# Expert stage: 32x32 block transposes on VectorE in place of TensorE, with quarter-row gathers and reordered weight rows

## The chip, the cores and the metric

The kernel runs on one NeuronCore of a Trainium2 chip. The metric is the device time of one execution in microseconds (us). All data is float32. DVE is VectorE, ACT is ScalarE, POOL is GpSimd, PE is TensorE, SP is the engine that only issues transfers.

## The reference

One layer of a hybrid backbone over 640 tokens (128 of context, 512 latent) of 1024 channels: a token mixer (bidirectional mLSTM, Fourier and pooling branches, sigmoid gates, output projection) and then a hierarchical mixture of experts. Only the second half is touched here:

```
x   = LN1(alpha * x + gate1 * TokenMix(u))
u2  = x * (1 + scale2) + shift2
x   = LN2(alpha * x + gate2 * HierMoE(u2))

HierMoE: group = top1(softmax(u2 @ w_r1 + b_r1)) of 4
         expert = top2 of the 4 experts of that group, weights softmax * group probability
         y[t] = sum over the 2 experts e of  w[t,e] * ( silu(u2 @ up_a[e]) * (u2 @ up_b[e]) ) @ w_down[e]
w_up  [16, 1024, 2*512],  w_down [16, 512, 1024]
```

## The kernel before

The first 660 us or so compute the token mixer, the first layer norm, `u2` (stored to DRAM as `u2_rows`) and the routing. Routing gives each of the 1280 (token, expert) assignments a slot; the slots of an expert are padded to sub-tiles of 32 (`SUB`). With these inputs there are 48 sub-tiles, in 24 pairs, and every expert has 2 to 6 of them.

**Weights.** SP loads the 16 experts in order, each as 12 pieces of 512 KB (8 of `w_up`, 4 of `w_down`), in `load_expert` (line 637, the transfer at L647). Piece q holds 128 rows of 4 KB, row p of it going to partition p of `staged`. `staged` has room for two experts. Before it issues a piece, SP waits until the same piece of the expert before has landed, and from the third expert on until the same piece of the expert two before has been copied out of `staged` (L549). So at most 12 pieces are under way. ACT (L1020) and DVE (L1534) copy the pieces into `expert_w`, the one set of weights that TensorE reads: ACT pieces 0, 2, 4, 8, 10, DVE pieces 1, 3, 5, 6, 7, 9, 11. The up pieces of the next expert are copied during the last sub-tile of the present one, its down pieces during the first sub-tile of the next. Each copy waits until TensorE is done with the piece it overwrites.

**Rows.** For each pair POOL gathers 128 half rows of 2 KB (`gather`, L773) into `xg`; TensorE transposes them with 16 products by the identity (`transpose_rows`, L1936, 32 instructions a pair), ACT copies the result (L1043) to `xT`.

**A sub-tile** on TensorE (`sub_tile`): 32 up products of 32 tokens by 256 columns, four at a time side by side in the array (L1961, 64 instructions); the down products of the sub-tile before (L1946, 32 instructions); then a wait for the SwiGLU output of this one (`hid`), four products by the identity that transpose it (L1971, 8 instructions); and for the first of a pair the rows of the next pair. ACT takes the sigmoid (L1062), DVE multiplies twice (L1551, L1553), ACT copies the transposed `hid` to `hidT` (L1072) and evicts the down products (L1050), POOL scatters them to `y_slots` in DRAM (L795). A semaphore `late`, raised by DVE at the end of its sub-tile (L1564), holds back the up products of the next from their seventh piece on.

**After the experts** the last sub-tile's rows are stored by ACT (L1093), POOL gathers two rows per token (L817), TensorE weights and adds them (L1993), DVE and ACT do the second layer norm, SP stores the output (L673).

The order in each engine's program is written out by hand; nothing reorders it.

Of the kernel before, what the change touches and what calls it, by code (L numbers as in the profile page):

```python
# [10 lines left out]
I32 = mybir.dt.int32  # L11
ALU = mybir.AluOpType
# [43 lines left out]
def shape_constants():  # L56
# [23 lines left out]
    tok = 2 * (p[:, None] + P * np.arange(NT)[None, :])  # L80
    tiles = np.broadcast_to(np.arange(2 * MAXP + 1)[None, :], (P, 2 * MAXP + 1))
    starts = 2 * SUB * tiles
    full_subs = np.broadcast_to(np.r_[-1, SUB * np.arange(1, T // SUB)][None, :], (P, T // SUB))
    parts = [("ident", ident), ("mask_f", mask_f), ("mask_b", mask_b), ("tri", tri), ("iota", iota % (2 * SUB) - 2 * SUB), ("chan", chan),
             ("c128", c128), ("s128", s128), ("sel", sel), ("pri", pri), ("tok", tok), ("tiles", tiles), ("starts", starts), ("full_subs", full_subs), ("half", (p // (2 * SUB))[:, None]),
# [115 lines left out]
def backbone(nc, where, x_prompt, x_sample, c, state_C, state_n, state_m, c_ctx, ln_in_g, ln_in_b, w_mod, b_mod, w_in,  # L201
# [38 lines left out]
    with ExitStack() as ctx:  # L240
# [108 lines left out]
        xg = R_p[:, 0:BW]  # L349
        xT = R_p[:, BW:2 * BW].rearrange("p (i t) -> p i t", i=4)  # L350
        hid, sig_h, hidT = (R_p[:, 2 * BW + i * P:2 * BW + (i + 1) * P] for i in range(3))
        y_sb = [R_p[:, 3 * BW + i * 256:3 * BW + (i + 1) * 256] for i in range(2)]
# [3 lines left out]
        def rt(*shape):  # L356
# [10 lines left out]
        logits, ranks = rt(NT, 20), rt(NT, 20)  # L367
# [5 lines left out]
        e12, prod32 = (rt(2 * NT, NE) for _ in range(2))  # L373
# [8 lines left out]
        rt(2 * NT * MAXP)  # L382
        hot_place = rounded("hot_place", "R_h", hot_at, 2 * NT * P).rearrange("p (n t) -> p n t", n=2 * NT)
        hot_tile = rounded("hot_tile", "R_h", tile_at, 2 * NT * MAXP).rearrange("p (n t) -> p n t", n=2 * NT)
# [29 lines left out]
        pool_scratch = cols(1)  # L414
# [4 lines left out]
        tile_idx = sb("tile_idx", [P, MAXP + 2], I32)  # L419
        y_idx = sb("y_idx", [P, LAST + 1], I32)  # L420
        y_idx_now = [sb(f"y_idx_now_{i}", [P, 1], I32) for i in range(2)]
        idx_now = sb("idx_now", [P, 1], I32)
# [9 lines left out]
        reached = lat_flat[:, 0:2 * NT * (MAXP + 1)].rearrange("p (n t) -> p n t", n=2 * NT)  # L432
        sub_cmp = lat_flat[:, 2 * NT * (MAXP + 1):2 * NT * (MAXP + 1) + NE * (T // SUB)].rearrange("p (e m) -> p e m", e=NE)
        tile_cmp = R_s[:, 0:(LAST + 1) * NE].rearrange("p (j e) -> p j e", j=LAST + 1)
        sub_exp = R_s[:, (LAST + 1) * NE:(LAST + 1) * (NE + 1)]
        a_ = 2 * NT * (MAXP + 1) + NE * (T // SUB)
        hot_raw = R_s[:, 640:640 + 2 * NT * MAXP].rearrange("p (n t) -> p n t", n=2 * NT)
        change, pair_word, pair_cmp = (lat_flat[:, a_ + i * (LAST + 1):a_ + (i + 1) * (LAST + 1)] for i in range(3))
# [9 lines left out]
            "f_std", "fine_exp", "gathered", "gb_loaded", "hT_full",  # L448
# [7 lines left out]
            "wr_loaded", "out_half", "u2_half", "x1_ready", "x_back", "x_back_late", "x_loaded", "x_loaded1", "x_ready", "x_spilled", "xT_full",  # L456
# [107 lines left out]
        def _(sp):  # L564
# [113 lines left out]
        def _(pool):  # L678
# [87 lines left out]
            def gather(pair):  # L766

                if not isinstance(pair, int) or pair:
                    nc.gpsimd.tensor_copy(idx_now[:], tile_idx[:, bass.ds(pair, 1)] if not isinstance(pair, int)
                                          else tile_idx[:, pair:pair + 1]).then_inc(S["idx_col"], 1)  # L770
                pool.wait_ge(S["idx_col"], pair + 1)
                nc.gpsimd.tensor_tensor(pool_scratch, const("one"), const("one"), ALU.add)
# [6 lines left out]
            last_but_one = pool.value_load(plan[0:1, MAXP:MAXP + 1], min_val=NE // 2 - 2, max_val=MAXP - 2)  # L779

            was_read(pool, "slots")

            def next_gather(pair):
                pool.wait_ge(S["xT_full"], pair)
                pool.wait_ge(S["gathered"], 16 * pair)
                gather(pair)

            def store_rows(n, i):

                pool.wait_ge(S["y_ready"], n)  # L790
# [3 lines left out]
                nc.gpsimd.tensor_tensor(pool_scratch, const("one"), const("one"), ALU.add)  # L794
# [4 lines left out]
            next_gather(1)  # L799
            next_gather(2)  # L800
            store_rows(1, 0)
            with pool.Fori(1, last_but_one) as pair:
                next_gather(pair + 2)
                store_rows(2 * pair, 1)
                store_rows(2 * pair + 1, 0)
            for pair in (last_but_one, last):
                store_rows(2 * pair, 1)
                store_rows(2 * pair + 1, 0)
# [14 lines left out]
        def _(act):  # L823
# [220 lines left out]
            copy_rows(0)  # L1044

# [6 lines left out]
            def sub_tile(pair, i, word, first=False, last=False):  # L1052
# [55 lines left out]
        def _(dve):  # L1108
# [353 lines left out]
            def for_both(a):  # L1462
# [16 lines left out]
            ch(tt(reached, const("starts")[:, 0:MAXP + 1].rearrange("p (a t) -> p a t", a=1).to_broadcast([P, 2 * NT, MAXP + 1]),  # L1479
                  sl.rearrange("p (n a) -> p n a", a=1).to_broadcast([P, 2 * NT, MAXP + 1]), ALU.is_le))  # L1480
            ch(nc.vector.tensor_reduce(my_tile, reached, AX.X, ALU.add), wait=False)
            ch(tt(hot_raw, reached[:, :, 0:MAXP], reached[:, :, 1:MAXP + 1], ALU.subtract))
            ch(stt(my_place, my_tile, -2.0 * SUB, sl, ALU.mult, ALU.add), wait=False)
            tt(hot_tile.rearrange("p (s j) t -> p s j t", s=2), hot_raw.rearrange("p (s j) t -> p s j t", s=2),
               const("tok").rearrange("p (s j a) -> p s j a", s=1, a=1).to_broadcast([P, 2, NT, MAXP]), ALU.mult).then_inc(S["onehots"], 1)
            dve.wait_ge(S["dve_chain"], ch.n)
            for n_ in range(2 * NT):
                ts(hot_place[:, n_], const("iota"), my_place[:, n_:n_ + 1], None, ALU.is_equal).then_inc(S["onehots"], 1)
            ch(nc.vector.tensor_copy(tile_idx[:, MAXP:], const("half").to_broadcast([P, 2])), wait=False)
# [3 lines left out]
            ts(idx_now[:], bank(1)[:, 0:1], const("half"), None, ALU.add).then_inc(S["idx_col"], 1)  # L1493
            release(ts(tile_idx[:, 0:MAXP], bank(1)[:, 0:MAXP], const("half"), None, ALU.add), "slots")
# [20 lines left out]
            stt(plan[:, 0:MAXP], change[0:1, 0:LAST:2], 64.0, word, ALU.mult, ALU.add).then_inc(S["plan_ready"], 1)  # L1515

# [24 lines left out]
            def sub_tile(pair, i, word, first=False, last=False):  # L1541
# [68 lines left out]
        def _(pe):  # L1610
# [312 lines left out]
            for n_ in range(2 * NT):  # L1923
                pe.wait_ge(S["onehots"], 1 + n_ + 1)
                i = mm(bank(1)[:, 0:MAXP], hot_place[:, n_], hot_tile[:, n_], start=(n_ == 0), stop=(n_ == 2 * NT - 1))
# [5 lines left out]
            def transpose_rows(pair):  # L1931
                pe.wait_ge(S["gathered"], 16 * (pair + 1))
                for k in range(4):
                    for g in range(4):
                        at = k * P + SUB * g
                        i = mm(ps[SUB * g:SUB * (g + 1), 4, k * P:(k + 1) * P], xg[:, at:at + SUB], ident, start=True, stop=True)  # L1936
                i.then_inc(S["xT_full"], 1)
            tr(bank(6)[:, 0:P], ident, ident).then_inc(S["down_step"], KF)
            transpose_rows(0)

            def down_product(s):
# [78 lines left out]
```

## Time and profile before

| | us |
|---|---|
| median of 3 runs | 1017.48 |
| lowest, highest | 1016.16, 1019.41 |
| the profiled execution | 1015.79 |
| its span | 1014.0 |
| PE busy (share of the span) | 906.7 (89%) |
| DVE busy | 427.2 (42%) |
| ACT busy | 336.4 (33%) |
| POOL busy | 206.7 (20%) |

The span is what the profiler recorded; the execution's own time is 1.79 us longer. The busy time of TensorE counts overlapping products as modelled by the profiler, so it isn't TensorE at its peak. The rows that matter are shown below: the chain of waits (what released what, followed back from the end), stretches of the span with the busy time of each engine and the DMA engines, and the transfers.

### The profile page before, as it was taken

What the parts mean: (1) busy time and instruction counts of PE and PEld (TensorE: products, weight loads), DVE (VectorE), ACT (ScalarE), POOL (GpSimd) and SP (SyncE); (2) the same over time, 40 slices, a digit from 0 to 9 for tenths busy, and PEclk for the clock granted to TensorE, in tenths of its full rate; (3) what the DMA queues carried; (4) which work ended last, traced back from release to release, by engine and by line L of the source; (5) the groups of instructions that cost most, each with busy time, mean ns of one, the idle gap of its engine ahead of it and who ended that gap; (6) DMA issues with size and microseconds to landing.
All of it is one profiled execution on the core that took longest, in us unless ns stands there. A gap on an engine that the chain in (4) does not pass through costs nothing.

```text
span 1014.0 us, 22190 instructions
## 1 busy us (share of the span) xinstructions
PE 906.7 (89%) x8753; PEld 652.5 (64%) x8753; DVE 427.2 (42%) x858; ACT 336.4 (33%) x594; POOL 206.7 (20%) x295
## 2 busy tenths in 40 slices
PE   1799979999999999998999999659999999999953
PEld 0398768856777777776676778536656656665521
DVE  3633832002452556453132697644244432144318
ACT  1433302113253424323021410335254543344415
POOL 2276700000100000000000030013334433343240
PEclk9999979899999999999999998669999999999977
DMA  9968554432120302142020811799799999699462
GB/s 312 402 215 305 207 210 174 181 124 83 21 84 1 125 1 83 42 166 83 0 83 1 311 43 42 274 407 408 291 367 411 410 410 392 251 385 410 153 217 104
DMA packets 63946, 207.56 MB, mean 205 GB/s; under 512 B 7550, under 2 KB 7940, under 8 KB 60828
## 3 DMA queue, kind: packets, MB, share of 16 engines
q1 hardware_dynamic: 51536, 175.55, 45.5%
q0 software_dynamic: 8592, 26.39, 7.2%
q10 hardware_dynamic: 3772, 5.00, 1.5%
q8 instruction: 29, 0.48, 0.2%
q14 instruction: 17, 0.14, 0.0%
HBM read 186.96 MB, written 19.96 MB: 204 GB/s over the span
## 4 chain that ended last, share of the span: by engine, by line
PE 70%; DVE 10%; ACT 6%; DMA 5%; POOL 3%; issue 3%; SPq 1%; ACTq 0%; DVEq 0%; POOLq 0%
PE ps L1699 24%; PE ps L1961 15%; PE ps L1946 6%; PE ps L1616 6%; PE ps L1685 3%; DMA ring<-in_w_mod 2%; PE ps L1936 2%; PE ps L1816 2%; ACT expert_w L1020 2%; PE ps L1753 1%; DVE R_x L1235 1%; DMA R_p<-u_rows,idx_now 1%; ACT w_hi L862 1%; POOL R_x L722 1%; PE ps L1993 1%
## 5 line engine op out<-in xcount | busy, mean ns | idle before, releaser
L1961 PE MATMUL ps<-expert_w,R_p 128*32 128x256 f32 x3072 | 175.6, 381 | 0.9 <-ACT R_p L1043 0.7
L1961 PEld LDWEIGHTS ps<-expert_w,R_p 128*32 128x32 f32 x3072 | 99.3, 110 | 59.9 <-issue 1.9
L1699 PE MATMUL ps<-w_hi,uT_hi 128*128 128x512 f32 x320 | 133.5, 417 | 4.4 <-ACT R_x L959 2.4
L1699 PE MATMUL ps<-w_lo,uT_hi 128*128 128x512 f32 x320 | 127.0, 397 | 0.0
L1190 DVE TENSOR_TENSOR w_lo<-ring,w_hi 128x1024 fp32r<-128x1024 f32 x52 | 66.5, 1305 | 126.3 <-ACT w_hi L862 125.5
L1946 PE MATMUL ps<-expert_w,R_p 128*32 128x256 f32 x1536 | 91.7, 379 | 0.5 <-ACT R_p L1072 0.5
L1020 ACT COPY expert_w<-staged 128x1024 f32 (+1 forms) x87 | 85.5, 1044 | 19.1 <-PE ps L1961 7.5
L1534 DVE COPY expert_w<-staged 128x1024 f32 x105 | 69.5, 692 | 43.3 <-PE ps L1961 25.7
L1551 DVE TENSOR_TENSOR R_p<-R_p,ps 128x128 f32<-128x128 f32 x48 | 13.8, 288 | 146.4 <-ACT R_p L1062 146.4
L1699 PEld LDWEIGHTS ps<-w_hi,uT_hi 128*128 128x128 f32 x320 | 60.6, 189 | 20.9 <-issue 4.0
L1946 PEld LDWEIGHTS ps<-expert_w,R_p 128*32 128x32 f32 x1536 | 50.1, 110 | 33.3 <-ACT R_p L1072 0.8
L1699 PEld LDWEIGHTS ps<-w_lo,uT_hi 128*128 128x128 f32 x320 | 60.6, 189 | 14.3
L1699 PE MATMUL ps<-w_hi,uT_lo_a 128*128 128x512 f32 x160 | 63.9, 399 | 0.0
L862 ACT CAST w_hi<-ring 128x1024 fp32r<-128x1024 f32 x52 | 53.4, 1054 | 30.0 <-PE ps L1699 15.8
L1699 PE MATMUL ps<-w_hi,uT_lo_b 128*128 128x512 f32 x160 | 62.8, 392 | 0.0
L959 ACT ACTIVATE R_x<-ps 128x512 f32<-128x512 f32 x30 | 17.9, 597 | 117.0 <-PE ps L1699 116.9
L1685 PE MATMUL ps<-uT_hi,w_hi 128*128 128x320 f32 x192 | 46.6, 325 | 8.4 <-DVE w_lo L1190 8.4
L795 POOL DMA_INDIRECT y_slots<-R_p,y_idx_now x47 | 51.9, 1104 | 8.6 <-issue 5.8
L1279 DVE TENSOR_TENSOR R_x<-R_x,ps 128x512 f32<-128x512 f32 x20 | 13.8, 688 | 88.9 <-PE ps L1616 88.6
L1062 ACT ACTIVATE R_p<-ps 128x128 f32<-128x128 f32 x48 | 13.3, 276 | 100.6 <-PE ps L1961 100.6
L1685 PE MATMUL ps<-uT_hi,w_lo 128*128 128x320 f32 x192 | 44.7, 315 | 0.0
L1685 PEld LDWEIGHTS ps<-uT_hi,w_hi 128*128 128x128 f32 x192 | 33.2, 197 | 17.7 <-issue 17.7
(349 smaller groups left out, 1436.3 us busy)
## 6 DMA issues: line engine op xcount, KB each, us to landing
staged<-in_w_up SPq DMA_DIRECT2D x128, 512.0 KB, 10.6
staged<-in_w_down SPq DMA_DIRECT2D x64, 512.0 KB, 11.8
ring<-in_w_in SPq DMA_DIRECT2D x11, 2048.0 KB, 8.4
R_d<-in_w_mod SPq DMA_DIRECT2D x13, 1024.0 KB, 5.6
ring<-in_w_mod SPq DMA_DIRECT2D x8, 1024.0 KB, 21.1
y_slots<-R_s ACTq DMA_DIRECT2D x1, 4608.0 KB, 18.7
ring<-in_w_out SPq DMA_DIRECT2D x2, 2048.0 KB, 8.0
R_p<-in_w_mod SPq DMA_DIRECT2D x3, 1024.0 KB, 8.1
```

Source lines behind the costliest of these rows:

```text
L795: nc.gpsimd.indirect_dma_start(out=y_slots.rearrange("s (g n) -> (s g) n", g=4), out_offset=bass.IndirectOffsetOnAxis(ap=y_idx_now[i][:, 0 ...
L862: nc.scalar.copy(split_weights(name)[0][:, 2 * q:2 * q + 2], weights(name)[:, 2 * q:2 * q + 2]).then_inc(S["w_hi_done"], 1)
L1020: nc.scalar.copy(expert_w[:, q], src).then_inc(S[copied_by[q][0]], 1)
L1190: tt(lo[:, at], weights(name)[:, at], hi[:, at].bitcast(F32), ALU.subtract).then_inc(S["w_split"], 1)
L1534: nc.vector.tensor_copy(expert_w[:, q], src).then_inc(S[copied_by[q][0]], 1)
L1616: i = mm(out, lhs(k), rhs(k), start=(k == 0), stop=(k == n - 1))
L1685: i = mm(bank(gbank((part, c_, s)))[:, 0:HALF], (hi, lo)[a][:, k, c_ * P:(c_ + 1) * P], uT_parts(k)[b][:, half_cols(s)], start=(k == 0 and ...
L1699: i = mm(out, parts(k)[a][:, tok(j)], w[b][:, k], start=(k == 0 and a + b == 0), stop=(k == KD - 1 and b == 1))
L1816: i = mm(ps[:, b0 + h // 2, (h % 2) * HE:(h % 2) * HE + HE], lhs(h), rhs(h), start=True, stop=True)
L1936: i = mm(ps[SUB * g:SUB * (g + 1), 4, k * P:(k + 1) * P], xg[:, at:at + SUB], ident, start=True, stop=True)
L1946: i = mm(ps[SUB * g:SUB * (g + 1), 2, 0:256], hidT[:, SUB * k:SUB * (k + 1)], down_w[:, k, 256 * g:256 * (g + 1)], start=(k == 0), stop=(k ...
L1961: m = mm(ps[SUB * g:SUB * (g + 1), 0, 0:256].rearrange("p (h n) -> p h n", h=2), xT[:, k % 4, at:at + SUB], up_w[:, k, :, P * g:P * (g + 1 ...
```

## The change

The gather takes quarter rows (1 KB) for one sub-tile instead of half rows for a pair, into one of two buffers `xg[i]`. DVE transposes it in 32x32 blocks into `xT[i]`, and transposes `hid` into `hidT[i]`; TensorE's products by the identity and ACT's two copies of their results are gone. A block transpose leaves channel 256*g + 32*k + c of a token on partition 32*g + c, so weight piece k must hold rows 256*g + 32*k + c there. `load_expert` is changed to load them in that order: each piece is now four blocks of 32 adjacent rows, the blocks 256 rows (for `w_down` 128 rows) apart. The up products alternate between banks 0 and 1, the down products wait for the eviction of those before, and ACT copies the down pieces before that eviction. The routing makes its index lists per sub-tile instead of per pair.

```diff
             def load_expert(e):
-                up = w_up[0, e].rearrange("(k p) n -> p k n", p=P)
-                down = w_down[0, e].rearrange("(k p) n -> p k n", p=P)
+                up = w_up[0, e].rearrange("(a k i) n -> k a i n", a=4, i=SUB)
+                down = w_down[0, e].rearrange("(a k i) n -> k a i n", a=4, i=SUB)
...
-                    src = up[:, q:q + 1, :] if q < KD else down[:, q - KD:q - KD + 1, :]
-                    sp.dma_start(staged[:, e % 2, q:q + 1], src).then_inc(piece_loaded[q], 16)
+                    sp.dma_start(staged[:, e % 2, q], up[q] if q < KD else down[q - KD]).then_inc(piece_loaded[q], 16)

 # POOL
-            def gather(pair):
...
-                nc.gpsimd.indirect_dma_start(out=xg, out_offset=None, in_=u2_rows.rearrange("t (h n) -> (t h) n", h=2),
-                                             in_offset=bass.IndirectOffsetOnAxis(ap=idx_now[:, 0:1], axis=0)
-                                             ).then_inc(S["gathered"], 16)
-            gather(0)
+            def gather(n, i):
...
+                nc.gpsimd.indirect_dma_start(out=xg[i], out_offset=None, in_=u2_rows.rearrange("t (a n) -> (t a) n", a=4),
+                                             in_offset=bass.IndirectOffsetOnAxis(ap=idx_now[i][:, 0:1], axis=0)
+                                             ).then_inc(S[f"gathered{i}"], 16)
+            gather(0, 0)
+            gather(1, 1)
...
+            def next_gather(n, i):
+                pool.wait_ge(S["xT_ready"], n - 1)
+                gather(n, i)
...
+            for n in range(2, 5):
+                next_gather(n, n % 2)
             store_rows(1, 0)
...
+            with pool.Fori(1, last) as pair:
+                for i in range(2):
+                    next_gather(2 * pair + 3 + i, 1 - i)
+                    store_rows(2 * pair + i, 1 - i)

 # ACT
-            def copy_rows(pair):
-                act.wait_ge(S["xT_full"], pair + 1)
-                nc.scalar.copy(xT.rearrange("p i t -> p (i t)"), bank(4)).then_inc(S["xT_ready"], 1)
...
-                nc.scalar.activation(sig_h, bank(0)[:, 0:P], ACT.Sigmoid).then_inc(S["sig_done"], 1)
-                if i == 1 and not last:
-                    copy_rows(pair + 1)
+                nc.scalar.activation(sig_h[i], bank(i)[:, 0:P], ACT.Sigmoid).then_inc(S["sig_done"], 1)
                 if not first:
-                    evict(s - 1, 1 - i, pair, "y_ready")
                     with act.If((word & (16 if i else 64)) > 0):
                         for q in copies["down_by_act"]:
                             copy_piece(q, e, s)
                     act.end_ifs()
-                act.wait_ge(S["hT_full"], s + 1)
-                nc.scalar.copy(hidT, bank(6)[:, 0:P]).then_inc(S["hidT_ready"], 1)
+                    evict(s - 1, 1 - i, pair, "y_ready")

 # DVE
+            def transpose_rows(n, i, pair):
+                dve.wait_ge(S[f"gathered{i}"], 16 * pair + 16)
+                nc.vector.transpose(xT[i], xg[i]).then_inc(S["xT_ready"], 1)
+            transpose_rows(0, 0, 0)
...
+                if not last:
+                    transpose_rows(s + 1, 1 - i, pair + i)
                 dve.wait_ge(S["sig_done"], s + 1)
-                nc.vector.tensor_tensor(hid, sig_h, bank(0)[:, 0:P], ALU.mult).then_inc(S["silu_done"], 1)
+                nc.vector.tensor_tensor(hid, sig_h[i], bank(i)[:, 0:P], ALU.mult).then_inc(S["silu_done"], 1)
                 dve.wait_ge(S["silu_done"], s + 1)
-                nc.vector.tensor_tensor(hid, hid, bank(0)[:, P:2 * P], ALU.mult).then_inc(S["hid_ready"], 1)
+                nc.vector.tensor_tensor(hid, hid, bank(i)[:, P:2 * P], ALU.mult).then_inc(S["hid_ready"], 1)
+                dve.wait_ge(S["hid_ready"], s + 1)
+                nc.vector.transpose(hidT[i], hid).then_inc(S["hidT_ready"], 1)

 # PE
-            def transpose_rows(pair):
...
-            def down_product(s):
+            def down_product(s, i):
                 pe.wait_ge(S["hidT_ready"], s + 1)
+                if not isinstance(s, int) or s:
+                    pe.wait_ge(S["y_ready"], s + 1)
...
                 s = 2 * pair + i
-                if i == 0:
-                    pe.wait_ge(S["xT_ready"], pair + 1)
+                pe.wait_ge(S["xT_ready"], s + 1)
+                if not first or i:
+                    pe.wait_ge(S["sig_done"], s)
...
-                pe.wait_ge(S["hid_ready"], s + 1)
-                for g in range(4):
-                    m = mm(ps[SUB * g:SUB * (g + 1), 6, 0:P], hid[:, SUB * g:SUB * (g + 1)], ident, start=True, stop=True)
-                m.then_inc(S["hT_full"], 1)
-                if i == 0 and not last:
-                    transpose_rows(pair + 1)
```

## Rows read from the trace of the kernel before

**Rows 1.** The page, section 4: chain that ended last, shares of the span

```profile
PE 70%; DVE 10%; ACT 6%; DMA 5%; POOL 3%; issue 3%; SPq 1%; ACTq 0%; DVEq 0%; POOLq 0%
```

**Rows 2.** Chain of waits, one pair of sub-tiles; start us, us, what

```profile
692.58 3.45 PE ps L1961 x64
696.03 1.73 PE ps L1946 x32
697.76 0.22 PE ps L1971 x8
697.98 3.45 PE ps L1961 x64
701.43 1.73 PE ps L1946 x32
703.15 0.22 PE ps L1971 x8
703.37 0.87 PE ps L1936 x32
```

**Rows 3.** Chain of waits, start of the expert stage

```profile
672.62 6.94 DMA R_p<-u_rows,idx_now
...
680.69 3.45 PE ps L1961 x64
```

**Rows 4.** Stretch 745 to 800: us, busy PE PEld DVE ACT POOL, PEclk, DMA share, GB/s

```profile
745.00:800.00 55.00, 52.93 (x1066) 33.28 (x1061) 23.68 (x56) 28.56 (x51) 23.77 (x39) 1.00 1.03 409
```

**Rows 5.** DMA queues, 745 to 800: packets, MB, share of 16 engines

```profile
q1 hardware_dynamic: 5487, 19.97, 90.6%
q0 software_dynamic: 832, 2.49, 11.9%
```

**Rows 6.** The page, section 6: transfers, KB each, median us to landing

```profile
staged<-in_w_up SPq DMA_DIRECT2D x128, 512.0 KB, 10.6
staged<-in_w_down SPq DMA_DIRECT2D x64, 512.0 KB, 11.8
y_slots<-R_s ACTq DMA_DIRECT2D x1, 4608.0 KB, 18.7
```

**Rows 7.** The page, section 3: the queue of ACT's transfers, whole span

```profile
q10 hardware_dynamic: 3772, 5.00, 1.5%
```

**Rows 8.** Timeline of ACT: some of its thirteen transfers; L831 issues six

```profile
1.20 0.58 ACTq L831 DMA_DIRECT2D small<-in_c_ctx  x1
...
2.12 0.31 ACTq L831 DMA_DIRECT2D small<-in_ln_a_g  x1
...
967.14 1.83 ACTq L1093 DMA_DIRECT2D y_slots<-R_p  x4
```

**Rows 9.** Timeline of SP: first weight pieces, and the first of expert 5

```profile
639.62 2.59 SPq L647 DMA_DIRECT2D staged<-in_w_up  x5
...
735.70 4.94 SPq L647 DMA_DIRECT2D staged<-in_w_up  x8
```

**Rows 10.** Timeline of ACT: it copies the first pieces of expert 9

```profile
821.30 2.94 ACT L1020 COPY expert_w<-staged 128x1024 f32 x3
```

**Rows 11.** DVE groups, 600 to 1014: busy us, mean ns, idle before

```profile
L1534 DVE COPY expert_w<-staged 128x1024 f32 x105 | 69.5, 692 | 43.3 <-PE ps L1961 25.7 <-PE ps L1946 9.5 <-issue 5.8
L1551 DVE TENSOR_TENSOR R_p<-R_p,ps 128x128 f32<-128x128 f32 x48 | 13.8, 288 | 146.4 <-ACT R_p L1062 146.4
```

**Rows 12.** Timeline: the first up products, and the end of the stage

```profile
672.43 4.57 PE L1961 MATMUL ps<-expert_w,R_p 128*32 128x256 f32 x64 [0.71 <-ACT R_p L1043]
...
966.57 0.37 ACT L1050 COPY R_p<-ps 128x256 f32<-128x256 f32 x1 [2.13 <-PE ps L1946]
```

**Rows 13.** Stretches: beginning of the loads, a pause in them, the tail

```profile
660.00:680.00 20.00, 10.04 (x131) 6.46 (x135) 10.24 (x49) 8.79 (x13) 2.61 (x5) 0.64 1.03 407
...
727.00:736.00 9.00, 9.00 (x188) 5.69 (x180) 2.28 (x6) 2.93 (x8) 4.70 (x9) 1.00 0.17 55
...
967.00:1014.00 47.00, 19.40 (x40) 8.31 (x40) 25.29 (x25) 15.50 (x31) 9.65 (x11) 0.76 0.46 171
```

More of the change, by code:

```diff
@@ L79, in shape_constants @@
     pri = np.broadcast_to(np.arange(NG, 0, -1)[None, :], (P, NG))
[L80 removed]
+    tok = 4 * (p[:, None] + P * np.arange(NT)[None, :])
     tiles = np.broadcast_to(np.arange(2 * MAXP + 1)[None, :], (P, 2 * MAXP + 1))
[L82 removed]
+    starts = SUB * tiles
     full_subs = np.broadcast_to(np.r_[-1, SUB * np.arange(1, T // SUB)][None, :], (P, T // SUB))
[L84 to L85 removed]
+    parts = [("ident", ident), ("mask_f", mask_f), ("mask_b", mask_b), ("tri", tri), ("iota", iota % SUB - SUB), ("chan", chan),
+             ("c128", c128), ("s128", s128), ("sel", sel), ("pri", pri), ("tok", tok), ("tiles", tiles), ("starts", starts), ("full_subs", full_subs), ("group", (p // SUB)[:, None]),
              ("quarter", (4 * (p % SUB) + p // SUB - 4 * SUB)[:, None]),
@@ L348, in backbone, with moe_buffers @@
         down_w = expert_w[:, KD:]
[L349 to L352, printed above, removed]
+        def moe_buffers(at, n, count=2):
+            return [R_p[:, at + i * n:at + (i + 1) * n] for i in range(count)]
+        xg, xT, y_sb = (moe_buffers(i * BW, 256) for i in range(3))
+        sig_h, hidT = (moe_buffers(3 * BW + i * 256, P) for i in range(2))
+        hid = R_p[:, 4 * BW:4 * BW + P]
         rt_at = [0]
@@ L372, in backbone @@
         place = rt(NT, NE)
-        e12, prod32 = (rt(2 * NT, NE) for _ in range(2))
+        e12 = rt(2 * NT, NE)
+        prod32 = R_s[:, 512:512 + 2 * NT * NE].rearrange("p (n e) -> p n e", n=2 * NT)
         fine_val, chosen = rt(2 * NT), rt(NE)
@@ L776, in _ @@
-            gather(0)
+            def gather(n, i):
+                if not isinstance(n, int) or n >= 2:
+                    nc.gpsimd.tensor_copy(idx_now[i][:], tile_idx[:, bass.ds(n, 1)] if not isinstance(n, int)
+                                          else tile_idx[:, n:n + 1]).then_inc(S["idx_col"], 1)
+                pool.wait_ge(S["idx_col"], n + 1)
+                nc.gpsimd.tensor_tensor(pool_scratch[:, i:i + 1], const("one"), const("one"), ALU.add)
+                nc.gpsimd.indirect_dma_start(out=xg[i], out_offset=None, in_=u2_rows.rearrange("t (a n) -> (t a) n", a=4),
+                                             in_offset=bass.IndirectOffsetOnAxis(ap=idx_now[i][:, 0:1], axis=0)
+                                             ).then_inc(S[f"gathered{i}"], 16)
@@ L793, in store_rows @@
                 pool.wait_ge(S["y_idx_col"], n)
-                nc.gpsimd.tensor_tensor(pool_scratch, const("one"), const("one"), ALU.add)
+                nc.gpsimd.tensor_tensor(pool_scratch[:, 0:1], const("one"), const("one"), ALU.add)
                 nc.gpsimd.indirect_dma_start(out=y_slots.rearrange("s (g n) -> (s g) n", g=4),
@@ L797, in store_rows @@
                                              in_=y_sb[i], in_offset=None).then_inc(S[f"y_stored{i}"], 16)
-            next_gather(1)
-            next_gather(2)
+            for n in range(2, 5):
+                next_gather(n, n % 2)
             store_rows(1, 0)
[L802 to L808, printed above, removed]
+            with pool.Fori(1, last) as pair:
+                for i in range(2):
+                    next_gather(2 * pair + 3 + i, 1 - i)
+                    store_rows(2 * pair + i, 1 - i)
+            for i in range(2):
+                store_rows(2 * last + i, 1 - i)
+            pool.wait_ge(S["gathered0"], 16 * last + 32)
             pool.wait_ge(S["y_stored0"], 16 * last + 32)
@@ L1477, in _ @@
             sl = slot.rearrange("p s j -> p (s j)")
[L1479 to L1483, printed above, removed]
@@ new lines, in _ @@
+            ch(nc.vector.tensor_reduce(my_tile, reached, AX.X, ALU.add))
+            by_token = reached.rearrange("p (s j) t -> p s j t", s=2)
+            ch(tt(by_token, by_token, const("tok").rearrange("p (s j a) -> p s j a", s=1, a=1).to_broadcast([P, 2, NT, LAST + 1]), ALU.mult),
+               wait=False)
+            ch(stt(my_place, my_tile, -float(SUB), sl, ALU.mult, ALU.add))
+            tt(hot_tile, reached[:, :, 0:LAST], reached[:, :, 1:LAST + 1], ALU.subtract).then_inc(S["onehots"], 1)
@@ L1487, in _ @@
             for n_ in range(2 * NT):
                 ts(hot_place[:, n_], const("iota"), my_place[:, n_:n_ + 1], None, ALU.is_equal).then_inc(S["onehots"], 1)
-            ch(nc.vector.tensor_copy(tile_idx[:, MAXP:], const("half").to_broadcast([P, 2])), wait=False)
+            ch(nc.vector.tensor_copy(tile_idx[:, LAST:], const("group").to_broadcast([P, 2])), wait=False)
             ch(ts(y_idx[:], const("tiles")[:, 0:LAST + 1], 4.0 * SUB, const("quarter"), ALU.mult, ALU.add), wait=False)
             take(dve, "slots")
-            ts(idx_now[:], bank(1)[:, 0:1], const("half"), None, ALU.add).then_inc(S["idx_col"], 1)
@@ L1494, in _ @@
-            release(ts(tile_idx[:, 0:MAXP], bank(1)[:, 0:MAXP], const("half"), None, ALU.add), "slots")
+            for i in range(2):
+                ts(idx_now[i][:], bank(1)[:, i:i + 1], const("group"), None, ALU.add).then_inc(S["idx_col"], 1)
+            release(ts(tile_idx[:, 0:LAST], bank(1)[:, 0:LAST], const("group"), None, ALU.add), "slots")
             was_read(dve, "slots")
@@ L1982, in _ @@
             for i in range(2):
-                sub_tile(last, i, last=True)
-            down_product(2 * last + 1)
+                sub_tile(last, i)
+            pe.wait_ge(S["late"], 2 * last + 2)
+            down_product(2 * last + 1, 1)
             pe.wait_ge(S["diag_ready"], 2 * NT)
```

63 lines of the change are left out of this document (21 added, 42 removed).

## The prediction, made before the changed kernel was run

> **What bounds the kernel now.** I read the chain of waits first. TensorE holds 70% of it, DMA 5% [rows 1]. In the expert stage one pair of sub-tiles is a chain of TensorE alone: up 3.45, down 1.73, transposed `hid` 0.22, once more the same, then 0.87 for the rows of the next pair, 11.67 us in all [rows 2]. Then I read the stretches and the queues. The reader is to see that the DMA engines stand right behind TensorE: from 745 to 800 they are busy all the time and move 409 GB/s, 90.6% of it weight pieces and 11.9% gathers and scatters (the shares may overlap) [rows 4, 5]. Only where an expert has many sub-tiles do they pause, as from 727 to 736 at a share of 0.17 [rows 13]. So there are two limits within some per cent of one another, and a change is read against both: what it takes from TensorE, and what it does to the weight loads.
>
> **What the change takes from TensorE.** Per pair 0.22 + 0.22 + 0.87 = 1.31 us leave the chain [rows 2]; over 24 pairs 31.4 us. At the start the second sub-tile waits 6.94 us for the second gather and begins at 680.69 [rows 3]. The first two gathers are now issued together and need no matrix product, so it could begin near 674.3; 6.4 us more. The startup product itself stays as it is.
>
> **What it adds to DVE, ACT and POOL.** The two block transposes aren't in this trace. Per partition they handle 256 and 128 elements. The low bound is the copy's rate, 692 ns for 1024, hence 0.17 and 0.09 us; the high bound is four times the 288 ns of the 128-element product, that is 1.15 and 1.15 us; I take 0.4 and 0.3, near the product's time, since size and engine match it best [rows 11]. Either way it is small: DVE idles 146.4 us, 3 us a sub-tile, waiting for the sigmoid before L1551 [rows 11], and the transposed `hid` is only needed after the next 3.45 us of up products. What queues behind them is DVE's copies of pieces 6 and 7 and the flag `late`; they cost something only at the 15 changes of expert, at most the 2.3 us of the high bound each, 34 us; I take 0 to 1 us each. ACT loses two copies and gains nothing. POOL issues 48 gathers instead of 24; it was busy 23.77 of 55 us [rows 4], and one more gather of some 1.5 us every second sub-tile leaves room. Gathered bytes don't change. TensorE gets a wait of its own: the down products wait for ACT's eviction of the ones before, which ACT now does after its copies of down pieces, and the next up products queue behind. The eviction is due only after 3.45 us of up products; ACT's two copies there and the eviction, 2.0 and 0.4, fit in, so I price it at nothing.
>
> **What it does to the weight loads.** This term decides. A piece was 128 rows of 4 KB, the outermost count of the transfer 128 on both sides. Now the source is 4 blocks of 32 rows, which can't be walked as one row count, while the destination remains 128 partitions. Is such a transfer still dealt out over 16 DMA engines? The queue of ACT lets me count how transfers are dealt. Its 3772 packets [rows 7] contain the data packets of thirteen transfers: 128 rows of constants, 38 rows in the six small transfers of L831 (8, 8, 4, 2, 8, 8 rows), 1024 for the gate columns, 2304 of 2 KB for the 4608 KB [rows 6], and 4 x 32 for L1093 [rows 8]: 3622. The remaining 150 are exactly 16 for each of the seven transfers with 32 or more rows (112) and 8, 8, 4, 2, 8, 8 for the six others (38). So each transfer ends with one closing packet per engine, and the number of engines goes by the outermost rows. A four-row transfer gets four. No row shows one whose two sides differ in their outermost count, as 4 and 128 do here; I take it that the smaller governs, because each engine needs a whole share of both sides.
>
> The price by rows: 16 engines move 410 GB/s, so a piece of 524,288 bytes takes 1.28 us and one engine moves 25.6 GB/s [rows 4]. The bounds are 16 engines, 1.28 us, and 4 engines, 5.11 us a piece. I take the 4 engines and the same four each time, since every transfer is dealt from the same end. 192 pieces [rows 6] are then 192 x 5.11 = 982 us. They begin at 639.6 [rows 9]; add 2 us until data flows. Gathers and scatters, still 128 rows, use all 16 engines; their share is 11.9% of 55 us for 9.4 sub-tiles, 0.70 us an engine per sub-tile [rows 5], for 47 sub-tiles 33 us, and the last stores of `u2` some 2 us. These come on top, because the four engines have no idle time. The last piece lands at 639.6 + 2 + 982 + 35 = 1659.
>
> The Trainium skill, page DMA: Bandwidth & Descriptors, section Why a DMA increments its semaphore by 16 and not by 1, says that the microcode looks at the slowest dimension of each access pattern and takes the largest number of engines up to 16 that divides both sizes. By this rule the count is 4 here, and the page adds that on SP's queue it is always the lowest-numbered ones. By that rule the sum is the one just made; had the 128 rows alone counted, it would be the first rival's. The trace agrees as far as it goes, by the 150 closing packets [rows 7], and shows nothing on which engines they are.
>
> **From the last piece to the end.** At that moment DVE waits for piece 11 of the last expert. Its copy takes 0.7 us [rows 11], with the waits around it 1.5. It then raises `late`, and TensorE has left: a quarter of an up product 0.86, down 1.73, up 3.45, down 1.73, down 1.73 [rows 2], together 9.5. TensorE will have been mostly idle before; in such a stretch its granted clock was 0.64, between its two levels of 1.2 and 2.4 GHz [rows 13], and its first 64 products took 4.57 instead of 3.45 [rows 12, 2]. At half clock throughout it would be 19; I take 13.5. So the last eviction begins at 1659 + 1.5 + 13.5 = 1674. From there to the end it was 1014.0 - 966.57 = 47.4 [rows 12], which nothing in the change shortens. The span is 1721.5, the profiled execution's time 1.8 more, 1723, and the median of before is 1.7 above its profiled execution. I forecast 1723. The 31 + 6 us saved on TensorE vanish: its 48 x 5.18 = 249 us now lie inside 1020 us of loading.
>
> **The rivals.**
> *A, the pieces still run on 16 engines.* It would be so if the 128 destination rows alone set the deal, or if successive transfers took different fours (12 are under way at a time). For it: every 128-row load ran at 409 GB/s [rows 4]. Against it: the four-row transfer with its four closing packets [rows 7]. Then TensorE's gain counts as far as DMA lets it. An expert costs DMA 12 x 1.28 = 15.4 us plus 0.70 per sub-tile for three, 17.1 to 17.5, while one of two sub-tiles needs TensorE for 10.4 only. Loads 0 to 4 were continuous until 727 [rows 13], and the next began at 735.70 [rows 9]. Freed earlier by TensorE, that one can begin at 727 at best. ACT copied expert 9 at 821.30 [rows 10], after five more loads. With 5 x 17.1 = 85.5 and its last pieces some 4 us behind, it would be 808: a gain of 13. The remaining 24 sub-tiles bring 24 x 0.65 = 15.7. Together 29, hence 1017.5 - 29, roughly 990 (983 to 1004 with the bounds of DVE). This is the case on the other side, not slower than before. It decides from fourteen engines a piece on: the end is 641.6 + 192 x 20.46/k + 35 + 62.5 for k engines, and with fewer than fourteen that lies above 1014.
>
> *B, 16 engines, and DVE's new work delays the copies at every change of expert.* With the high bound, 15 x 2.3 = 34 against 29 gained: 1022. For it, the position of the transposes ahead of pieces 6 and 7. Against it, the small sizes [rows 11]. With half the high bound it would be 1005, a small gain.
>
> *C, eight engines.* If the deal goes by another divisor, a piece takes 2.56 us: 641.6 + 491 + 35 + 62.5 = 1230, and 1232 executed. Nothing speaks for eight but that it lies between.
>
> **Chances.** Forecast 0.81; A 0.13; B 0.03; C 0.03. Within the forecast the uncertain terms are the engine's rate (q1's 19.97 MB at 90.6% of 16 x 55 us are 25.0 GB/s, and so up to 23 us more [rows 5]), the overlap of the gathers (0 to 35 us), and the tail (10 us either way): 1675 to 1770. I widen this to 1640 to 1800, as a shape never seen here may run slower or less evenly; that leaves out 0.19 or so, the other cases. Such a kernel's measurement can't tell less than 0.3% from no change. Slower by over 0.3%: forecast, C and a third of B, 0.85; faster: nearly all of A and half of B, 0.13; within 0.3%: 0.02.
>
> **What the changed profile would show.** The stage's DMA rate near 105 GB/s at a DMA share of 0.26 to 0.3. Queue q1's packets fewer by 192 x 12 = 2304, with 4 closing packets a piece instead of 16. A median from issue to landing near 60 us for `staged` instead of 10.6 and 11.8, since 12 pieces wait in line. TensorE busy about a quarter of the stage, at a lower clock. DVE and ACT waiting for `staged` in the chain, and DMA holding over half of it. No L1936 or L1971 group; the two transposes on DVE at 0.2 to 0.6 us each. The last piece lands 62 us before the end of the span. The prediction is wrong if the stage runs at 400 GB/s: then A holds, the chain is TensorE's, and each pair takes near 10.36 us wherever loads keep up. If the rate lies between 150 and 350, the engines were dealt otherwise than by four.

## The result and the profile after

The changed kernel takes 1707.86 us (median, 1706.9 to 1710.49); the kernel before, on the same chip, 1016.82. The ratio is 1.679, 95% interval 1.676 to 1.682. The forecast was 1723, the range 1640 to 1800.

The page of the changed kernel, sections 3 (queue: packets, MB, share of 16 engines) and 4 (the chain of waits, shares of the span), and two stretches of the same length within the stage (us, busy PE PEld DVE ACT POOL, PEclk, DMA share, GB/s):

```profile
q1 hardware_dynamic: 49232, 175.54, 26.7%
q0 software_dynamic: 9024, 26.52, 4.6%
...
SPq 57%; PE 29%; DVE 4%; DMA 3%; ACT 2%; issue 2%; POOL 2%; ACTq 0%; DVEq 0%; POOLq 0%
SPq L646 56%; PE ps L1698 16%; PE ps L1615 4%; PE ps L1684 2%; DMA staged<-in_w_down 2%; DMA ring<-in_w_mod 1%; PE ps L1815 1%; PE ps L1752 1%; ACT w_hi L859 1%; DVE R_x L1223 1%; POOL R_x L721 1%; PE ps L1983 1%; POOL R_x L720 1%; PE ps L1635 1%; PE ps L1885 0%
```

```profile
700.00:1000.00 300.00, 114.25 (x1488) 54.60 (x1488) 45.77 (x127) 37.47 (x60) 42.90 (x93) 0.66 0.29 114
1300.00:1600.00 300.00, 101.08 (x1344) 48.45 (x1344) 41.38 (x104) 32.07 (x50) 39.06 (x84) 0.65 0.29 113
```

What the reader is to see: where TensorE held 70% of the chain [rows 1], SP's weight transfers (L646) now hold 56% of it. In the stage the DMA engines move 113 GB/s at a share of 0.29, against 409 at 1.03 [rows 4]; the two stretches are alike, so this is a steady limit and no hiccup. The bytes of q1 are those of before (175.54 MB against 175.55), but its packets are fewer: 51,536 on the page before, 49,232 now, 2304 less. That is 192 pieces x 12: each weight transfer ends with 4 closing packets, not 16.

Queue q1 alone in the changed kernel, 700 to 1600 (packets, MB, share of 16 engines):

```profile
q1 hardware_dynamic: 22870, 90.84, 24.8%
```

24.8% of sixteen engines is 99% of four. 90.84 MB in 24.8% of 16 x 900 us is 25.4 GB/s for an engine at work, against 25.0 before [rows 5]. An engine is as fast as it was; only a quarter as many are at work.

SP's weight transfers in the changed kernel, with the time SP spent on each (ns, min/median/max), and two of the waits (us in total, times, longest):

```profile
L646 SPq DMA_DIRECT2D staged<-in_w_up x128: 526/5042/11919, 641.4 to 1600.0; - x128
L646 SPq DMA_DIRECT2D staged<-in_w_down x64: 526/4799/10835, 668.9 to 1621.1; - x64
```

```profile
DVE expert_w L1529 <- DMA staged<-in_w_up: 447.6, 62, 9.9
ACT expert_w L1017 <- DMA staged<-in_w_up: 315.1, 40, 9.3
```

DVE and ACT now wait for the up pieces for 447.6 and 315.1 us. The median of 5.04 us is close to the price of a piece on four engines, 5.11 in the prediction: once a few are under way, SP can't hand over a piece faster than one is moved.

The stage's end in the changed kernel's timeline (start us, us, engine, line, operation, idle before and its releaser):

```profile
1636.44 0.69 DVE L1529 COPY expert_w<-staged 128x1024 f32 x1 [7.94 <-DMA staged<-in_w_down]
1643.15 1.04 ACT L1017 COPY expert_w<-staged 128x1024 f32 x1 [12.53 <-DMA staged<-in_w_down]
...
1648.20 0.69 DVE L1529 COPY expert_w<-staged 128x1024 f32 x1 [11.06 <-DMA staged<-in_w_down]
...
1648.97 1.94 PE L1956 MATMUL ps<-expert_w,R_p 128*32 128x256 f32 x16 [16.82 <-DVE small L1563]
...
1661.29 0.37 ACT L1042 COPY R_p<-ps 128x256 f32<-128x256 f32 x1 [2.21 <-PE ps L1940]
```

DVE copies the last piece as it lands; TensorE, held by `late`, has waited 16.82 us for it. The last eviction starts 13.1 us later, and the span ends 47.4 us after that, the same 47.4 as before [rows 12].

DVE's new operations, in the groups of the changed kernel:

```profile
L1509 DVE STREAM_TRANSPOSE R_p<-R_p 128x256 f32<-128x256 f32 x48 | 21.3, 443 | 19.8 <-issue 17.1 <-DMA R_p<-u_rows,idx_now 2.2
L1552 DVE STREAM_TRANSPOSE R_p<-R_p 128x128 f32<-128x128 f32 x48 | 14.9, 311 | 1.7
```

### The profile page after: what moved, and what is told of

It reads as the page before. It is cut to its first block, busy times and chain, and to the rows that moved or that the text cites. A ratio compares the mean times of both kernels' runs of the same rounds, so it can differ in the third digit from the quotient of the medians.

```text
span 1708.7 us, 19993 instructions
## 1 busy us (share of the span) xinstructions
PE 970.2 (57%) x7602; PEld 640.0 (37%) x7602; DVE 464.6 (27%) x955; ACT 318.4 (19%) x522; POOL 224.9 (13%) x369
## 3 DMA queue, kind: packets, MB, share of 16 engines
q1 hardware_dynamic: 49232, 175.54, 26.7%
## 4 chain that ended last, share of the span: by engine, by line
SPq 57%; PE 29%; DVE 4%; DMA 3%; ACT 2%; issue 2%; POOL 2%; ACTq 0%; DVEq 0%; POOLq 0%
SPq L646 56%; PE ps L1698 16%; PE ps L1615 4%; PE ps L1684 2%; DMA staged<-in_w_down 2%; DMA ring<-in_w_mod 1%; PE ps L1815 1%; PE ps L1752 1%; ACT w_hi L859 1%; DVE R_x L1223 1%; POOL R_x L721 1%; PE ps L1983 1%; POOL R_x L720 1%; PE ps L1635 1%; PE ps L1885 0%
## 5 line engine op out<-in xcount | busy, mean ns | idle before, releaser
L1956 PE MATMUL ps<-expert_w,R_p 128*32 128x256 f32 x3072 | 241.0, 472 | 646.8 <-DVE R_p L1509 347.7
L1956 PEld LDWEIGHTS ps<-expert_w,R_p 128*32 128x32 f32 x3072 | 105.9, 132 | 765.7 <-DVE R_p L1509 356.3
L1529 DVE COPY expert_w<-staged 128x1024 f32 x105 | 72.9, 694 | 721.8 <-DMA staged<-in_w_up 447.6
L1017 ACT COPY expert_w<-staged 128x1024 f32 (+1 forms) x87 | 90.6, 1045 | 516.4 <-DMA staged<-in_w_up 315.1
L1940 PE MATMUL ps<-expert_w,R_p 128*32 128x256 f32 x1536 | 121.1, 470 | 0.7 <-ACT R_p L1042 0.7
L768 POOL COPY idx_now<-tile_idx 128x1 int32 (+1 forms) x47 | 8.6, 183 | 577.2 <-DVE R_p L1509 577.2
L1940 PEld LDWEIGHTS ps<-expert_w,R_p 128*32 128x32 f32 x1536 | 60.0, 141 | 62.7 <-issue 42.8
L772 POOL DMA_INDIRECT R_p<-u_rows,idx_now x49 | 48.8, 996 | 14.6 <-issue 13.6
L792 POOL DMA_INDIRECT y_slots<-R_p,y_idx_now x47 | 48.3, 1028 | 12.4 <-issue 10.7
L788 POOL COPY y_idx_now<-y_idx 128x1 int32 (+1 forms) x47 | 8.8, 187 | 250.0 <-ACT R_p L1042 249.9
```

What stands on the lines that cost most here:

```text
L772: nc.gpsimd.indirect_dma_start(out=xg[i], out_offset=None, in_=u2_rows.rearrange("t (a n) -> (t a) n", a=4), in_offset=bass.IndirectOffset ...
L792: nc.gpsimd.indirect_dma_start(out=y_slots.rearrange("s (g n) -> (s g) n", g=4), out_offset=bass.IndirectOffsetOnAxis(ap=y_idx_now[i][:, 0 ...
L1017: nc.scalar.copy(expert_w[:, q], src).then_inc(S[copied_by[q][0]], 1)
L1529: nc.vector.tensor_copy(expert_w[:, q], src).then_inc(S[copied_by[q][0]], 1)
L1940: m = mm(ps[SUB * g:SUB * (g + 1), 2, 0:256], hidT[i][:, SUB * k:SUB * (k + 1)], down_w[:, k, 256 * g:256 * (g + 1)], start=(k == 0), stop ...
L1956: m = mm(ps[SUB * g:SUB * (g + 1), i, 0:256].rearrange("p (h n) -> p h n", h=2), xT[i][:, SUB * k:SUB * (k + 1)], up_w[:, k, :, P * g:P * ...
```

## Experiments

My theory: the transfer's outermost count of 4 puts it on four DMA engines, and this alone makes the slowdown. The rivals: the new waits, gathers or transposes cost the time; or reading scattered blocks is slow in itself. All expectations below were written before the runs. Where an expectation gives packet times, they are means over the 4 KB weight packets of the trace (medians for 159).

**1. Rows in their old order.** The changed kernel; the channels meet the wrong weight rows.

```diff
-                up = w_up[0, e].rearrange("(a k i) n -> k a i n", a=4, i=SUB)
-                down = w_down[0, e].rearrange("(a k i) n -> k a i n", a=4, i=SUB)
+                up = w_up[0, e].rearrange("(k p) n -> p k n", p=P)
+                down = w_down[0, e].rearrange("(k p) n -> p k n", p=P)
...
-                    sp.dma_start(staged[:, e % 2, q], up[q] if q < KD else down[q - KD]).then_inc(piece_loaded[q], 16)
+                    src = up[:, q:q + 1, :] if q < KD else down[:, q - KD:q - KD + 1, :]
+                    sp.dma_start(staged[:, e % 2, q:q + 1], src).then_inc(piece_loaded[q], 16)
```

> The changed kernel with the weight rows loaded as before (128 adjacent rows a piece, 128 rows on both sides); all else of the change stays. It multiplies channels by the wrong weight rows; only its time counts. Theory (the transfer's four blocks put it on four DMA engines): the loads go back to 16 engines and some 409 GB/s, and the time is rival A's, 990 (983 to 1004). Rival (the new waits and DVE's transposes cost the time, or the smaller gathers do): it stays far above 1017, near 1700 if they carry all of it.

Measured 985.45 us, ratio 0.969 (0.966 to 0.972). All of the slowdown is gone and a gain of 31 us has come out: rival A, 990 forecast. Two views of this variant, the chain (start us, us, what) and the stretch 745 to 800:

```profile
693.89 3.45 PE ps L1957 x64
697.34 1.73 PE ps L1941 x32
699.07 3.45 PE ps L1957 x64
702.52 1.73 PE ps L1941 x32
...
758.88 17.50 DMA staged<-in_w_up
```

```profile
745.00:800.00 55.00, 53.64 (x995) 36.78 (x988) 32.19 (x80) 26.77 (x42) 33.17 (x61) 1.00 1.03 407
```

A pair takes 10.36 us instead of 11.67 [rows 2], the 1.31 us of the transposes and nothing else. But the chain now also runs through the weight loads, at 407 GB/s: the second limit that stood behind TensorE has come to the front. It reaches TensorE by way of DVE, whose program puts three copies of the next expert's pieces ahead of the row transpose. Timeline of the same variant:

```profile
809.74 0.69 DVE L1530 COPY expert_w<-staged 128x1024 f32 x1 [2.15 <-DMA staged<-in_w_up]
...
810.84 6.05 PE L1957 MATMUL ps<-expert_w,R_p 128*32 128x256 f32 x64 [6.17 <-DVE R_p L1510]
```

After the start there are three such waits, 7.8 us in all. No run puts the transpose ahead of the copies.

**2. The new load alone.** The kernel before with the changed `load_expert` and nothing more; wrong weight rows.

> The kernel before with nothing changed but the order in which weight rows are loaded (four blocks of 32 rows a piece). It too multiplies by the wrong rows. Theory: 1708 within 10, as the changed kernel, with DMA near 113 GB/s: the load alone makes the slowdown, and what the rest of the change saves is hidden under it. Rival (the slowdown needs the new gathers or transposes): near 1017.

Measured 1711.08, ratio 1.683 (1.678 to 1.688), within the 10 us of the theory. One edit of the source pattern carries the whole loss, and everything else in the change, 31 us of it good, is hidden under the loads (1711 with the old expert stage, 1708 with the new).

**3 and 4. The number of blocks.** `a=16, i=8` and `a=8, i=16` in the changed kernel, wrong rows again.

> The changed kernel with each piece cut into 16 blocks of 8 adjacent rows instead of 4 of 32 (wrong rows again). Theory (the outermost count of the source, 16, sets the number of engines): 16 engines, the time of the variant with the rows in order, near 990. Rival (reading from scattered blocks is what is slow, by DRAM or by descriptors): slower than or as slow as four blocks, 1700 or more.

> The changed kernel with 8 blocks of 16 rows a piece (wrong rows again). Theory: 8 engines, 205 GB/s of weights, 2.56 us a piece: 641.6 + 491 + 35 + 60 = 1228, give or take 15. Rival (scattered blocks are slow whatever their number): near 1700; rival (only a count below eight is penalised): near 990.

Stretch 745 to 800 of the variant with 8 blocks, then of the one with 16:

```profile
745.00:800.00 55.00, 33.63 (x544) 17.73 (x548) 15.43 (x42) 12.99 (x22) 17.47 (x36) 0.81 0.55 220
```

```profile
745.00:800.00 55.00, 36.54 (x580) 19.72 (x576) 19.01 (x47) 14.30 (x22) 17.87 (x35) 0.84 1.03 276
```

Queue q1 on the two pages, in the same order:

```profile
q1 hardware_dynamic: 50000, 175.55, 37.3%
```

```profile
q1 hardware_dynamic: 51536, 175.55, 51.3%
```

Eight blocks: 1236.8 us (forecast 1228 within 15), DMA share 0.55. Four, eight and sixteen blocks give shares of 0.29, 0.55 and 1.03, gathers included, and the packets say it exactly: 51,536 with 16 closing packets a transfer, 192 x 8 fewer with eight blocks, 192 x 12 fewer with four. The engines in use follow the block count. The rival "scattered blocks are slow whatever their number" falls. Sixteen blocks: all engines busy, but only 276 GB/s, and 1051.54 to 1121.22 over four executions, median 1098 (the profiled one took 1083.68). Neither expectation held: the count of engines is right, and something else slows them.

**5. Another order of channels.** A whole version of the change: piece k holds row 8p+k (`w_down`: 4p+k) on partition p, 128 rows at one pitch, and DVE transposes with a stride.

```diff
-                up = w_up[0, e].rearrange("(a k i) n -> k a i n", a=4, i=SUB)
-                down = w_down[0, e].rearrange("(a k i) n -> k a i n", a=4, i=SUB)
+                up = w_up[0, e].rearrange("(p k) n -> k p n", p=P)
+                down = w_down[0, e].rearrange("(p k) n -> k p n", p=P)
...
-                nc.vector.transpose(xT[i], xg[i])
+                nc.vector.transpose(xT[i].rearrange("p (k t) -> p k t", k=KD), xg[i].rearrange("p (c k) -> p k c", k=KD))
...
-                nc.vector.transpose(hidT[i], hid)
+                nc.vector.transpose(hidT[i].rearrange("p (k t) -> p k t", k=KF), hid.rearrange("p (c k) -> p k c", k=KF))
```

> A whole version of the change with another order of channels: DVE's two transposes read every eighth (rows) and every fourth (hid) column, so that partition p needs weight rows 8p+k (w_down: 4p+k) for piece k, and the source counts 128 rows at a pitch of 32 KB (16 KB) instead of 4 blocks. Theory A (engines are dealt by the outermost count alone): 16 engines, about 985, DVE's transposes as before. Theory B (from the run with 16 blocks, which had all 16 engines busy and its packets at 243 ns instead of 163: sixteen engines that read 256 KB apart slow one another): here too an engine's rows begin 256 KB after its neighbour's, so 1050 to 1120. I hold B somewhat likelier, 60 to 40.

Measured 985.24, ratio 0.970 (0.968 to 0.973), so A; I had held B likelier. Here too each eight partitions' rows begin 256 KB after those of the eight before, and 745 to 800 ran at 408 GB/s, so that spacing isn't what ails the sixteen blocks. Groups of DVE in this version:

```profile
L1509 DVE STREAM_TRANSPOSE R_p<-R_p 128x256 f32<-128x256 f32 x48 | 31.4, 654 | 15.8 <-issue 13.1 <-DMA R_p<-u_rows,idx_now 2.7
L1552 DVE STREAM_TRANSPOSE R_p<-R_p 128x128 f32<-128x128 f32 x48 | 20.7, 430 | 1.7
```

The strided read makes the transposes 0.21 and 0.12 us longer (443 and 311 ns unstrided) and costs no time that shows: DVE has room.

**6. Four transfers a pair of pieces.** The change's own order, each transfer 32 partitions x 2 rows; a whole version too.

```diff
+                up = w_up[0, e].rearrange("(a k i) n -> a i k n", a=4, i=SUB)
+                down = w_down[0, e].rearrange("(a k i) n -> a i k n", a=4, i=SUB)
...
+                    for a in range(4):
+                        src = up[a][:, q:q + 2] if q < KD else down[a][:, q - KD:q - KD + 2]
+                        sp.dma_start(staged[SUB * a:SUB * (a + 1), e % 2, q:q + 2], src).then_inc(piece_loaded[q], 16)
```

> A whole version of the change with its order of rows, but each pair of pieces loaded by four transfers of 32 partitions x 2 rows of 4 KB (256 KB each, 24 an expert instead of 12); copies wait for all four. Theory (engines by the outermost count, 32 on both sides, so 16; engines 8 KB apart in DRAM): back to some 400 GB/s and 985 to 990; a pair of pieces must be whole before its first copy, 1 to 3 us at the changes of expert. Rival 1 (sixteen engines that write into 32 partitions share too little of the memory's width): half the rate, and some 1200. Rival 2 (24 issues of 0.4 us an expert on SP hold it back): not at 15 us an expert, since they take 9.6.

Measured 1168.97 (1136.8 to 1173.08), near the 1200 of rival 1. All engines are busy, which rules out rival 2, but they move only 246 GB/s:

```profile
745.00:800.00 55.00, 38.36 (x620) 20.27 (x612) 17.39 (x44) 14.70 (x23) 17.57 (x36) 0.84 1.04 246
```

**7 and 8. Reading side or writing side?** In the first, experiment 6's transfers read from rows 32 KB apart (`"(a i s k) n -> a i k s n"`); in the second, experiment 3's sixteen blocks lie nearer together (`"(m a s i) n -> m s a i n"`).

> Transfers of 32 partitions x 2 rows of 4 KB as in the variant with block transfers (1169 us, packets 275 ns), but the source rows of one transfer lie 32 KB (w_down: 16 KB) apart over 1 MB, as in the strided variant (985 us, 164 ns), instead of side by side in 128 KB. The rows within a partition are permuted, so only the time counts. Theory D (DRAM: engines that read within few neighbouring 32 KB regions, or all at the same place within theirs, slow one another): fast, 985 to 1000. Theory S (sixteen engines that write into only 32 partitions at a time slow one another): slow, 1130 to 1180, packets near 275 ns. I give S 55, D 45.

> The variant with 16 blocks of 8 rows (1098 us, packets 243 ns), with the blocks of one piece 64 KB apart instead of 256 KB (w_down 128 KB); wrong rows again. Theory D (DRAM: what matters is where sixteen engines read at once): blocks that spread over every 32 KB region of 1 MB are read fast, so 985 to 1000. Theory S (a source counted in two dimensions deals eight neighbouring partitions to each engine, and engines that write into the same 32 partitions slow one another, wherever they read): slow as with 256 KB, 1050 to 1120, packets near 243 ns. I give S 55, D 45.

The first (its transposes are the strided ones of experiment 5): 1174.93 (ratio 1.156, 1.153 to 1.159), 244 GB/s in 745 to 800. Spreading what it reads over 1 MB changes nothing, which points to the side where the transfers write, 32 partitions at a time; no run varies that side alone. Their smaller size isn't the cause: experiment 9's transfers are 256 KB too, but cover 128 partitions, and in slices of 745 to 800 they ran at up to 413 GB/s. The second: two executions, 1044.39 and 1122.21, the same spread as with the blocks 256 KB apart. That speaks against the reading side as well, but the spread of some 70 us between executions of one kernel is as large as any difference. Its profiled execution, the one of 1044.39, moved 324 GB/s, not 276. Why 16 blocks of 8 partitions run unevenly stays open.

**9. Half the weight bytes.** Experiment 1 with `w = 1024 if e < 2 else 512` columns of each weight row loaded; the stale half makes the results wrong, the compute instructions are all there.

> The variant with the rows in order, but from the third expert on only the first half of each weight row is loaded (2 KB descriptors), so the results are not the reference's; every compute instruction stays. It takes away the limit by the weight loads. Theory: what TensorE alone gains is 31.4 + 6.4 = 38 us, so 979 or up to 3 lower, against 985 with whole loads: DMA held back 6 to 9 us. Rival (the loads hold back nothing; the stage is TensorE's and the copies' throughout): 985 as with whole loads.

Measured 972.21, ratio 0.958 (0.955 to 0.961). Against experiment 5 on the same chip (985.24, whole loads) the loads hold back 13 us, where I had 6 to 9. The timeline of TensorE shows the last up products of this variant (first fence) and of experiment 1 (second):

```profile
917.05 3.64 PE L1958 MATMUL ps<-expert_w,R_p 128*32 128x256 f32 x64
```

```profile
928.46 3.64 PE L1957 MATMUL ps<-expert_w,R_p 128*32 128x256 f32 x64
```

The second up products began at 678.74 and 678.14. With half the bytes the 46 sub-tiles between take 5.18 us each, exactly up plus down: between these two points TensorE never waits, not even at a change of expert. With whole loads they take 5.44, before 6.04 (680.51 to 958.40).

**10 and 11. A better load.** Experiment 5's version with two neighbouring pieces in one transfer, so that a descriptor is an 8 KB run, and the same version again beside it.

```diff
-                    sp.dma_start(staged[:, e % 2, q], up[q] if q < KD else down[q - KD]).then_inc(piece_loaded[q], 16)
+                    src = up[:, q:q + 2] if q < KD else down[:, q - KD:q - KD + 2]
+                    sp.dma_start(staged[:, e % 2, q:q + 2], src).then_inc(piece_loaded[q], 16)
```

> The strided version (985.2) with two neighbouring pieces in one transfer of 1 MB, so that each descriptor is an 8 KB run; six transfers an expert instead of twelve. Where loads are the limit (13 us of the time, by the run with half the bytes), theory: an 8 KB packet took 309 ns against 2 x 159 in the trace of before, 2.8% less, so 16 x 15.4 x 0.028 = 7 us less transfer time, of which 1 to 4 reach the end: 981 to 984. Rival (pairs must be whole before the first copy and both freed before the next load, one more piece of 1.28 us at each of 14 changes): 985 to 995.

> The strided version once more, beside the one above and in five rounds, to compare the two on one chip: 985 within 2.

Measured 983.05 (ratio 0.966, 0.965 to 0.968) and 986.02 (0.969, 0.967 to 0.971). As forecast, but the intervals touch; a gain of the row pairs is likely and not shown. Both versions compute the reference and beat both kernels, by 31 to 34 us against the kernel before.

## Why the prediction was right

**What bounds the kernel.** Right: two limits close to one another, TensorE and the weight loads. Experiment 1 shows the second taking over as soon as the first is eased.

**What leaves TensorE.** 1.31 us a pair: measured 11.67 to 10.36. At the start I had expected 6.4 us and got 2.4: the second up products begin at 678.14 in experiment 1 against 680.51 in the timeline before, and not at 674.3. The 3.8 us between are four things. The first gather lands 2.0 us later; it goes out at 665.96, 2.5 later than before (663.44), and 1.3 of that are the routing's index lists, now twice as long, while the other 1.2 were there before DVE began on the lists, and no run ties them to the change. DVE's transpose of the rows takes 0.5. The first up products took 5.41 us at a low clock (granted 0.68 from 672 to 678, against 0.81 before; from 665 to 672 TensorE was busy for 0.7 us, before for 1.9), not 4.57 [rows 12]. And TensorE now waits 0.5 for the first sigmoid, a wait that the change adds and the prediction left out.

**DVE, ACT, POOL.** The transposes take 443 and 311 ns; I had taken 400 and 300. With half the bytes (experiment 9) the new order of these engines costs TensorE nothing between the second and the last up products. With whole loads DVE's order passes the loads' delay on, as experiment 1 shows; how much of it another order would save is open.

**The weight loads, the deciding term.** By the dealing counted from the closing packets [rows 7] I put a piece on four engines at 5.11 us, with the gathers 5.28. From 700 to 1600 a piece took 5.19, gathers included (90.84 MB of 512 KB pieces in 900 us). From the first issue to the last piece I had 1019 us; the first was issued at 641.4 and the last copied from 1648.20, 1006.8 us. What is missing fits the overlap of the gathers, named as uncertain: in that stretch the weight packets fill 99% of four engines, and those of the gathers and scatters 3.9% of every engine on top. The price was right, and experiment 2 shows that the place was too. That a source of 4 against a destination of 128 is dealt by the smaller was taken without a row that showed it; the 4 and 8 closing packets bear it out.

**The tail.** 15 us forecast, 13.1 measured. The granted clock was 0.57 from 1648 to 1653, then 1.00: it recovered after the first products, earlier than the 13.5 us had allowed for. Then 47.4 as said.

**Where it was wrong.** I had said that a piece would land some 60 us after its issue, because 12 wait in line. They don't wait there: SP itself is held for 5 us in each issue, and the last piece, issued at 1621.13, was copied 27 us later. So about five are under way, not twelve, and the chain names SP's issues (57%) and not DMA (3%), where I had expected DMA to hold over half. The total doesn't depend on it, since the engines never run dry. TensorE was busy for a third of the stage (101 to 114 of 300 us), not a quarter: at the low clock (granted 0.65) an up product took 472 ns in the mean, before 381.

That the same four engines serve every transfer is not seen directly, since no run names the engines. The 27 us speak for it: a piece with four engines to itself would land some 5 us after its issue, while the last one landed 27 us after its issue, and at the start of the loads ACT's copies of landed pieces begin 5.0 us apart (656.81, 661.79, 666.79), as from one line.

One reading of the bounds was wrong: by the sum for k engines the end is at 1019.7 with fourteen, above 1014, so the loads still decide there.

**Rival A**, at 990, was met within 5 us by the variant in which its condition holds. Its terms were off in opposite directions: 6.4 us at the start was 2.4; the stalls at the changes of expert, some 9 us before ((6.04 - 5.835) x 46), vanish when the loads don't limit (experiment 9), and I had counted them as staying; the loads take back 13, not 9. That the sum came out so near is in part luck.

## What to carry to other kernels

A transfer's outermost count is part of its speed: when a rearranged source turns 128 rows into a few blocks, count the closing packets or compute the rate of one piece before anything else, for 4 engines of 16 cost 691 us here, where the compute saved 31. When a layout asks for rows in a new order, look for the order with one pitch over all 128 partitions and put the stride where it is cheap, here in VectorE's read (0.33 us a sub-tile, hidden). And where two limits are near one another, price the change against both.

## What the runs showed of the hardware

- A source of 4, 8 or 16 blocks against 128 partitions kept the DMA engines busy at shares of 0.29, 0.55 and 1.03, and each transfer ended with 4, 8 or 16 closing packets. This agrees with the rule of the Trainium skill, page DMA: Bandwidth & Descriptors, section Why a DMA increments its semaphore by 16 and not by 1: the largest number of engines up to 16 that divides the slowest counts of both sides.
- With 128 rows, four blocks or eight, an engine at work moved 24.9 to 25.4 GB/s of weights (q1's MB over its share of 16 engines' time).
- Sixteen busy engines aren't enough. From 745 to 800, with 32 partitions a transfer, they moved 244 to 246 GB/s, wherever they read (14.6 to 14.8 an engine); with 16 blocks of 8 partitions 276 and 324 (16.7 and 19.7); with 128 rows 407 to 409.
- When the engines fall behind, the issuing sequencer is held. The median of an issue was 0.40 us before, 1.00 in experiment 1, where sixteen engines ran without a pause, 2.41 with eight blocks and 5.04 with four; about five transfers were then under way.
- DVE's block transposes of float32: 443 ns for 128x256, 311 for 128x128; with a strided read 654 and 430.
